# A hybrid decoder layer on eight cores: x ahead of the weights, samples' values in column tiles, w_d in 22 pieces

## What was changed

In the first part:
- seven x buffers (`NX`) in place of three, the four new ones in space that q and the samples' chunks use later;
- POOL waits for the fourth prompt tile of x before it issues the weights, w_conv ahead of w_qkv;
- the convolution is written out by kind (cg, xc, bg) for all n, with tile 16's part in ci = 0, and four turns in each of ci = 0 to 2;
- tile 16's k, v, q, kt and qb come after ci = 1; the h spills after ci = 2, the y spills after ci = 2 and 3;
- the first tap of the convolution moves from POOL to ACT, with four buffers each for cg and the taps;
- no K chunk is in the first part: `K0` comes after proj(0).

In the attention and behind it:
- all 64 K chunks of pair 0 are in slots 0 to 63; V groups come two to a slot; pair 1's soft items and V groups begin in the last slots;
- the four matmuls of a V group write four column tiles (32 columns of `wz`, PSUM partitions 32n to 32n + 31) and the sum over tiles is made once, in `odT`, by a matmul with `sum16` in place of the transposes;
- the first three w_m pieces are issued ahead of w_o, with two gaps in `fill` behind;
- w_ao, the final norm's weights and w_d come at f = 8, w_d in 22 pieces of 256 KB, two with each gate_up.

```diff
-        turn_next(3)
-        whole("k", 16)
...
-        emit("K0", 0)
...
+        turn_next(5)
+        for ci in range(4):
+            for j, kd in enumerate(("cg", "xc", "bg")):
+                if ci == 0:
+                    for n in range(4):
+                        whole(kd, 4, n)
+                for n in range(4):
+                    whole(kd, ci, n)
+                    if (4 * j + n) in (0, 2, 4, 6):
+                        turn_next(1)
...
+        emit("K0", 0)
...
-                    fill += [("i", "wo")] + [("i", "wm", 0, n) for n in range(3)] + merge(0)
+                    fill += [("i", "wm", 0, n) for n in range(3)] + [("i", "wo"), ("gap", 1), ("gap", 1)] + merge(0)
...
+                if dec[0][0] == "V":
+                    sample_item(dec.pop(0))
...
-            if f0 == 10:
-                emit("part4")
-                emit("wao")
-                emit("wd")
+            for _ in range(min(2, NF - wd_next)):
+                emit("wd", wd_next)
+                wd_next += 1
             gate_up(0, f0)
...
-                    return pe.matmul(out[0:16, :], wz[:, tk, :], vch[j % NV][:, (n % 2) * 512:(n % 2) * 512 + 512],
-                                     start=st, stop=sp_)
+                    return pe.matmul(out[32 * n:32 * n + 32, :], wz_all[:, tk * 16:tk * 16 + 32],
+                                     vch[j % NV][:, (n % 2) * 512:(n % 2) * 512 + 512], start=True, stop=True)
...
+            pool.wait_ge(x_land[4], 16)
+            for g in (1, 2, 0):
+                pool.dma_start(out=wc_t[g], in_=wconv_in[g]).then_inc(wc_land[g], 16)
```

More of the change, by code:

```diff
@@ L177, in build_program @@
         ubuf = R0.take([128, 4, 2 + NM + T])
-        cvt = [R0.take([128, 512]) for _ in range(2)]
+        cvt = [R0.take([128, 512]) for _ in range(2)] + [z_t[:, 4 * i:4 * i + 4, :].rearrange("p a b -> p (a b)") for i in range(2)]
+        cgE = R0.take([128, 4, NM + ND])
+        cvE = R0.take([128, 4, ND])
         S0 = Region(arena, OTR.start, GTR.end)
-        xt = [S0.take([128, D]) for _ in range(3)]
+        Q0 = Region(arena, QT.start, QT.end)
+        NX = 7
+        xt = [S0.take([128, D]) for _ in range(3)] + [Q0.take([128, D])] + kch
         xn = [S0.take([128, D], BF16) for _ in range(2)]
-        cgt = [S0.take([128, 512]) for _ in range(2)]
+        cgt = [S0.take([128, 512]) for _ in range(2)] + [Q0.take([128, 512]) for _ in range(2)]
         kT = KV.take([128, 4, T], BF16)
@@ L301, in build_program @@
         dec = [("K", 0, ch) for ch in range(NCH)]
-        turn_next(3)
-        whole("k", 16)
[L304 to L310, removed]
-        emit("K0", 0)
[L312 to L334, removed]
+        turn_next(5)
[8 more added lines that the diff above has]
+                        turn_next(1)
+                if ci == 3 and kd == "xc":
+                    emit("convout")
+            if ci == 1:
+                whole("k", 16)
+                emit("kcast", 16)
+                whole("v", 16)
+                emit("vcast", 16)
+                whole("q", 4, 0)
+                whole("kt", 16)
+                whole("qb", 0)
+            if ci == 2:
+                emit("hspill", 0)
+                emit("hspill", 1)
+            if ci >= 2:
+                emit("yspill", ci - 2)
         def proj(c):
@@ L415, in build_program @@
         dec += [("K", 1, ch) for ch in range(NCH)] + [("Kend", 1)] + samples_v(0)
+        dec += [("soft", 1, n) for n in range(6)] + samples_v(1)
         def sample_item(it):
@@ L526, in build_program @@
             whole(*e[1:])
-            if e[1] == "S3" and dec[0][0] in ("soft", "lead"):
+            if e[1] == "S3" and dec[0][0] != "V":
                 sample_item(dec.pop(0))
@@ L748, in inputs @@
                 elif kd in ("cg", "xc", "bg"):
+                    if key[1] == 4 and key[2] == 0 and kd == "cg":
+                        pe.wait_ge(*drained("turn", 16))
                     if key[1] == 4 and key[2] == 0:
```

112 lines of the change are left out of this document (58 added, 54 removed).

## The program it belongs to

```python
h = rms_norm(x); q, k, v, bg, cg, xc, ga, gb = split(h @ w_in)
o_att = stick_breaking(q, k, v, bias)          # samples: keys and values of the cache, by page table
y_conv = bg * conv3(cg * xc)                   # causal, width 3, per channel
x1 = x + (sigmoid(ga) * (o_att @ w_att_out) + sigmoid(gb) * (y_conv @ w_conv_out)) @ w_o
h2 = rms_norm(x1)
x2 = x1 + (silu(h2 @ w_gate) * (h2 @ w_up)) @ w_down
y = rms_norm(x2)                               # k, v and the conv state are outputs too
```

## Baseline

| | |
|---|---|
| median of 3 runs | 1778.53 us (1778.1 to 1792.03) |
| profiled execution | 1778.78 us, span of its slowest core (core 6) 1777.0 us |
| spans of the 8 cores | 1750.8 to 1777.0 us, mean granted TensorE clock 0.911 to 0.926 |
| busy: PE, DVE, ACT, POOL | 1423.8, 947.7, 693.8, 691.0 us |
| DMA | 231.88 MB, mean 130 GB/s |

### Profiler output for the unedited kernel

How to read it: one execution, slowest core, us unless ns; L and a number is a source line. 1 busy time by engine, 2 the same in 40 slices (tenths; PEclk the granted TensorE clock), 3 DMA queues, 4 the chain that set the end, 5 groups by cost and what they waited for, 6 DMA issues and landing times.

```text
span 1777.0 us, 23058 instructions; the slowest of 8 cores (1750.8 to 1777.0 us)
## 1 busy us (share of the span) xinstructions
PE 1423.8 (80%) x6844; PEld 566.6 (32%) x6844; DVE 947.7 (53%) x1521; ACT 693.8 (39%) x839; POOL 691.0 (39%) x536
## 2 busy tenths in 40 slices
PE   2587488887657878796999895689929889999998
PEld 1243233222212222232332232334303334444443
DVE  4478559899648879776555554522202235211122
ACT  1121035666537767676566774210101122211111
POOL 1129648888237877776344401131303300000000
PEclk9698789999979989998999998899959899999999
DMA  9424634444175665565999726557998844343221
GB/s 178 127 66 136 143 102 150 151 145 161 42 165 131 159 160 185 184 156 122 190 179 147 124 91 147 113 92 155 180 171 135 139 108 144 94 74 72 46 95 60
DMA packets 67436, 231.88 MB, mean 130 GB/s; under 512 B 8486, under 2 KB 8742, under 8 KB 62710
## 3 DMA queue, kind: packets, MB, share of 16 engines
q0 software_dynamic: 46224, 164.35, 44.8%
q1 hardware_dynamic: 21094, 66.07, 11.4%
HBM read 299.14 MB, written 28.45 MB: 184 GB/s over the span
## 4 chain that ended last, share of the span: by engine, by line
PE 54%; DVE 13%; DMA 13%; issue 10%; ACT 5%; POOL 2%; SPq 1%; DVEq 0%; ACTq 0%; POOLq 0%
PE ps L871 16%; PE ps L876 9%; DMA arena<-cache_v,arena 6%; PE ps L849 6%; PE ps L826 4%; DVE arena L1136 3%; DMA arena<-x 3%; PE ps L944 3%; PE ps L968 2%; PE ps L852 2%; PE ps L837 2%; PE ps L932 2%; DVE arena L1138 2%; PE ps L909 2%; DMA arena<-w_m 2%
## 5 line engine op out<-in xcount | busy, mean ns | idle before, releaser
L1461 POOL TENSOR_TENSOR arena<-arena 128x1024 f32<-128x1024 f32 x128 | 301.7, 2357 | 121.2 <-DVE arena L1146 74.6
L871 PE MATMUL ps<-arena 128*128 128x512 bf16 (+1 forms) x1760 | 328.8, 344 | 0.0
L1037 ACT ACTIVATE arena<-ps,arena 128x1024 bf16<-128x1024 f32 (+1 forms) x160 | 164.3, 1027 | 181.1 <-PE ps L945 178.1
L849 PE MATMUL ps<-arena 128*128 128x512 bf16 x768 | 200.4, 408 | 34.3 <-DMA arena<-w_m 31.6
L1398 POOL DMA_INDIRECT arena<-cache_v,arena x128 | 131.4, 1027 | 207.2 <-PE ps L837 176.0
L871 PEld LDWEIGHTS ps<-arena 128*128 128x128 bf16 x1760 | 148.4, 99 | 180.5 <-issue 24.6
L1011 ACT ACTIVATE arena<-ps,arena 128x1024 f32<-128x1024 f32 (+1 forms) x160 | 164.2, 1027 | 103.9 <-PE ps L913 63.1
L1103 ACT ACTIVATE arena<-ps 128x512 f32<-128x512 f32 (+1 forms) x110 | 56.3, 512 | 364.8 <-PE ps L871 336.1
L1334 DVE TENSOR_TENSOR arena<-ps,arena 128x512 bf16<-128x512 f32 (+1 forms) x110 | 62.5, 584 | 255.1 <-PE ps L871 254.1
L876 PE MATMUL ps<-arena 128*128 128x512 bf16 (+1 forms) x748 | 163.2, 379 | 0.0
L1151 DVE TENSOR_REDUCE arena<-arena 128x16 f32<-128x1024 f32 x128 | 155.2, 1213 | 13.2 <-POOL arena L1461 13.1
(11 more groups left out here) (144 smaller groups left out, 1679.3 us busy)
## 6 DMA issues: line engine op xcount, KB each, us to landing
arena<-w_m POOLq DMA_DIRECT2D x32, 768.0 KB
arena<-w_gu POOLq DMA_DIRECT2D x22, 1024.0 KB, 8.2
arena<-x SPq DMA_DIRECT2D x32, 512.0 KB, 3.6
arena<-x1s SPq DMA_DIRECT2D x32, 512.0 KB, 6.3
x1s<-arena SPq DMA_DIRECT2D x16, 512.0 KB
y<-arena SPq DMA_DIRECT2D x16, 512.0 KB, 2.9
arena<-w_d POOLq DMA_DIRECT2D x2, 2816.0 KB, 41.9
kp<-arena SPq DMA_DIRECT2D x16, 256.0 KB
```

The costliest lines, as they stand in the source:

```text
L849: return pe.matmul(out, w[:, off + n, :], rhs[:, n, :], start=st, stop=sp_)
L871: return pe.matmul(out[:, 0:nn], w[:, 0 if kd == "fg" else 1, n, (f % 2) * 128:(f % 2) * 128 + 128], h2[:, n, c0:c0 + nn], start=st, stop=sp_)
L1037: act.activation(w_t[s % 2][:, :, cols(s):512], pz(s)[:, :, cols(s):512], AF.Exp, bias=sbb[:, h:h + 1]).then_inc(wt_made, 1)
L1461: pool.tensor_tensor(k3, k3, qb_t.unsqueeze(1).broadcast_to([128, TK, 512]), ALU.mult).then_inc(k_multiplied, 1)
```

## Timing with the edit

Run time went down by 4.1%.

The changed kernel takes 1711.35 us (median of 5, 1701.46 to 1712.96) against 1782.29 before in the same series: a ratio of 0.9588, 95% interval 0.9559 to 0.9617.

What follows compares the result with a forecast made beforehand. It took a chain of waits, often on large DMA loads and gathers, to bound the kernel besides PE (80% busy). Terms -80 - 10 + 56 - 10 - 43 = -87 took the 1777 span to 1690, forecast 1692, range 1640 to 1742.

Steps and rivals of the forecast that it cites:

- B: Attention blocks 0 to 2 (slots 0 to 98): w_m wait gone, a new K gather wait; a gain of 10 (0 to 25).
- A: Start to ACT's first attention pass: 241.2 before, 161 forecast, a gain of 80.
- 8 for bg and the clock: In the first part's convolution: 8 us added for the bg weight and a half clock at the start.
- a new wait of 14 for the K chunk: Start of block 2: DVE meets the K gather 18 after its issue, gets it after 32.5; a new stall of 14.
- C: Attention block 3, from slot 99: four terms, -17, +43, +8 and +22, in sum a loss of 56.
- the paired slots: Slots 135 to 151 in block 3, V groups in pairs: 8.7 a slot by bytes, 140 against 97.5, +43.
- the block's end: Slots 159 to 163 of block 3: nine groups of pair 1 need 18 gathers; 37 against 15.7, +22.
- high bound from a gather's latency: Block 3's pair slots: latency of 12.6 and a ring of six buffers give 9.5 a slot, +80 for the block.
- the slower rival: Block 3: gather latency of 22 with six value buffers, 14.7 a pair slot, +182 in all, 1816 total; chance 0.03.
- D: merge(3) with f = 0 to 7: soft items gone, two more V groups, less crowding; a gain of 10 (0 to 20).
- E: f = 8 to 21: fewer V groups left and w_d in pieces; 186 before, 143 forecast, a gain of 43.
- Rivals: Four other outcomes: less gain, 1735 to 1760 (0.09); more, 1625 to 1640 (0.09); within 1% (0.04); slower, 1816 (0.03).

Runs made afterwards that it cites:

- the spread kernel: The change with block 2's loads spread: three w_m pieces one slot apart, w_o in eight 256 KB pieces behind merge groups; 1700.35 us, ratio 0.9537.
- Eight buffers: The change with eight value buffers in place of six for pair 0, the two new ones in space free in block 3; 1704.45 us, ratio 0.9593.

## Afterwards

### Why the prediction held, and where it failed

The time, 1711, lies in the range of 1640 to 1742 and the direction is right; the point, 1692, was 19 too low. Of these, 10 are the distance from the profiled execution, 1701.5, to the median: the sum started from the profiled execution of the kernel before, whose time is close to its median. The other 9.5 are terms of the sum; by the medians of the table they come to 12, and B alone is 6 of these.

- **A** was right in its order of events and nearly in size (161 forecast, 165 on core 2). Turns ended at 21.7, not 26, but the first weight was late: PE waited 7.2 for it, and the convolution began at 28.9. From there to ACT's first pass it took 136, and the sum has 135 for that, its 8 for bg and the clock included.
- **B failed.** The step was "its first piece lands in about 6 behind two slots without fill, and PE doesn't wait for it". It took 11.5 (401.4 to 412.9), over twice its own bytes' time (0.79 MB at 172 GB/s, 4.6), in the change's queue with 3.7 MB behind it, and 11.2 in the spread kernel with little behind it, and PE waited 8.2. Why it takes that long stays open. The other half, a new wait of 14 for the K chunk, was measured as 15.0. 24.5 went and 23.2 came. Spreading the loads showed the second to be curable and the first not by that. The 4 that slots 0 to 49 gained were not forecast, and no run separates them.
- **C** was right in all four terms within 5, but in part by luck. The sum puts the paired slots and the block's end on bytes alone. Leaving out half of the gathers takes 56 of bytes' time out of slots 135 to 151 (8.4 MB at 150 GB/s) and 16 out of the block's end, so by that reckoning all of the 48 should have come back, and 16 of the 22; 22 and 7 came back. Eight buffers showed 9 of the 48 to be the short ring, and half the gathers left a slot at 7.2. The high bound from a gather's latency (9.5 a slot) was not reached: 8.5. (By the 21 pair slots that the slower rival counts, 9.5 a slot makes C about +73 and not +80.)
- **D and E** came as forecast, -55 for -53. That E goes by its bytes was shown by the groups moved into it: 36 more gathers, 63 by their bytes, cost 68.
- **The rule on small dimensions** (the Trainium skill, TensorEngine Tiling, Theoretical Speedup: up to 4 times): a group went from 1.03 to 0.40, and two in a row from 1.89 to 0.61, 3.1 times; so the tiles do run at once, and the trace agrees with "up to". That the sum takes nothing for it was right within 5, shown by undoing them.
- **The rule on batching** (the Trainium skill, DMA: Bandwidth & Descriptors, Bandwidth: 1 MiB or more). With the small pieces f = 7 to 21 moves 166 GB/s at a share of 0.98, 169 when full; with two large ones it moves the same loads at 152 and 0.86, 177 when full. The rate is lower by some 4%, the way the rule has it. But two large DMAs are 13 slower in the same place, for what waits behind them.
- **Rivals.** None took place. The slower one needed a gather's latency of 18 in the paired slots; by the semaphores of their landings the gathers there took a median of 6.3 on core 2, at most 14.7, and a V group's longest wait for values was 5.0.

### What to carry to other kernels

Ask of each large load which small, urgent ones are issued behind it on the same queue, and what waits for those: moving a load to a place where its first reader no longer waits helps only if nothing else is in flight there. When a stretch runs with the DMA share near 1, count bytes and stop counting matmuls: gathers moved into such a stretch cost about their bytes (68 for 63), while one group in each of 16 slots, where the share was 0.84, cost some 7 for all of them together. But then try it with the bytes halved: what doesn't come back is something else. And x, which gates everything, goes ahead of weights that are needed later, by a wait if need be: issuing it first on another queue is not enough.

### What the runs showed of the hardware

- DMAs issued first on SP don't go first. With x issued on SP from 2.4 us on and 6.3 MB of casting weights at 4.0 to 7.2 on POOL's queue, x tiles were transposed 6 to 9 apart; with POOL waiting, 2.1 apart.
- A K gather issued behind 4.46 MB landed 28.9 later, and 30.0 before the change: the wait is about the time of what the queue holds (4.46 MB at 150 to 172 GB/s, 26 to 30). The three w_m pieces issued at 401.4 landed in turn, by their semaphores at 412.8, 417.9 and 422.4: the second and third 5.1 and 4.5 apart, about their bytes' time, the first only after 11.4. What the first shares the engines with was not tried.
- PE ran at 1.2 GHz in parts of the stretches that wait for gathers (PEclk 0.76 to 0.82 in block 3, 0.96 before at one group a slot). No run shows what that costs.
